# Decay exponentials of a state-space scan taken from a second table of rows in device memory

### Which function is being tuned?

```python
def ssd_chunk_scan(x, dt, a_head, bmat, cmat, s0):
    ...
    a_cs = jnp.cumsum(dt * a_head.reshape(SSD_G, e), axis=2)
    seg = a_cs[:, :, :, None] - a_cs[:, :, None, :]
    decay = jnp.exp(jnp.where(lower, seg, -jnp.inf))
    xdt = x * dt[..., None]
    cb = jnp.einsum('bclgn,bcsgn->bclsg', cmat, bmat)
    y_diag = jnp.einsum('bclsge,bcsgep->bclgep', cb[..., None] * decay, xdt)
    ...
    y_off = jnp.einsum('bclgn,bcgepn,bclge->bclgep', cmat, s_in, jnp.exp(a_cs))
    y = (y_diag + y_off).reshape(bsz, n, SSD_H, SSD_P)
```

### What was edited?

The exponential of the cumulative sums is taken once, on the 64-row transposed table, and stored as a second table in device memory (`grow_rows`). In the scan the factor is fetched as broadcast rows into buffers of its own (`ce`, one for each latent tile), and GpSimd multiplies those by C. ScalarE's exponentials of `rowb` are gone. The output matmuls no longer read `rowb`, so its refill waits for the clamp of VectorE instead of for the outputs, and there are three such buffers in place of four. A `ce` buffer is refilled for the next head group when the output matmuls that read it are done. Two skip-weight buffers move into memory of finished work, with one wait ahead of their first write.

```diff
--- before.py
+++ after.py
@@ -61,7 +61,7 @@
 O_BANK = 5
 MOD_BANK = 7
 MOD_SLOTS = 2 * SPL
-ROWS, SEGS = 4, 3
+ROWS, SEGS = 3, 3
 LOW_STEPS = 4
 TINY = 1e-36
 CBM_BANK = 6
@@ -435,6 +435,7 @@
         mw = Map(mz.at)
         kcum = mw.put("kcum", [2, P])
         acsT = mw.put("acsT", [NTOK])
+        growT = mw.put("growT", [NTOK])
         cv = mw.put("cv", [2, 388])
         ct = mw.put("ct", [2, 388])
 
@@ -446,7 +447,9 @@
         s1 = (s1a, s1b)
         pf = mk.put("pf", [512])
         rowb = mk.put("rowb", [ROWS, 2, 512])
-        dskip = [mk.put("dskip0", [P]), mk.put("dskip1", [P]),
+        ce = mk.put("ce", [TILES - 1, 2, 512])
+        spare = Map(dts_at + 5 * TILES * 64 * 4, dts_at + 7 * TILES * 64 * 4)
+        dskip = [spare.put("dskip0", [P]), spare.put("dskip1", [P]),
                  nc.alloc_sbuf_tensor_at("dskip2", [P, P], F32, offset=dts_at)]
         mh = Map(low, free)
         seg = mh.put("seg", [SEGS, 2, 512])
@@ -475,6 +478,7 @@
         dec_at = [bank[CBM_BANK + 1][:, NTOK + 64 + 32 * dr:NTOK + 96 + 32 * dr] for dr in range(2)]
 
         acs_dram = nc.dram_tensor("acs_rows", [64, NTOK], F32).ap()
+        grow_dram = nc.dram_tensor("grow_rows", [64, NTOK], F32).ap()
         h_dram = [nc.dram_tensor(f"h_rows{layer}", [NTOK, D], F32).ap() for layer in range(DEPTH)]
         y_dram = [nc.dram_tensor(f"y_rows{layer}", [MAX_BLOCKS * P, D], F32).ap() for layer in range(DEPTH)]
 
@@ -540,13 +544,14 @@
         dt_by_dve, dt_by_act, dt_ready, acs_out, rowb_in = (
             sem("dt_by_dve"), sem("dt_by_act"), sem("dt_ready"), sem("acs_out"),
             [sem(f"rowb_in{i}") for i in range(ROWS)])
+        ce_in, acs_kept = [sem(f"ce_in{i}") for i in range(TILES - 1)], sem("acs_kept")
         pads_ready, conv_ready, conv_out = sem("pads_ready"), sem("conv_ready"), sem("conv_out")
         wdt_ready, xw_ready, s0_in, s0_decayed, pf_out = (
             sem("wdt_ready"), sem("xw_ready"), [sem("s0_in0"), sem("s0_in1")], sem("s0_decayed"),
             sem("pf_out"))
-        seg_clamped, seg_exp, seg_masked, row_exp, ce_ready, dskip_ready, y_ready = (
-            sem("seg_clamped"), sem("seg_exp"), sem("seg_masked"), sem("row_exp"), sem("ce_ready"),
-            sem("dskip_ready"), sem("y_ready"))
+        seg_clamped, seg_exp, seg_masked, ce_ready, dskip_ready, y_ready = (
+            sem("seg_clamped"), sem("seg_exp"), sem("seg_masked"), sem("ce_ready"), sem("dskip_ready"),
+            sem("y_ready"))
         ysq_ready, ysq_added, yn_ready, yhi_ready, ylo_ready = (
             sem("ysq_ready"), sem("ysq_added"), sem("yn_ready"), sem("yhi_ready"), sem("ylo_ready"))
         stores, log_done = sem("stores"), sem("log_done")
@@ -688,6 +693,14 @@
                                  acs_dram[r:r + 4, t * P:(t + 1) * P].partition_broadcast(P)).then_inc(
                         rowb_in[n % ROWS], 16)
 
+            def fetch_growth(hg, t):
+
+                for dr in range(2):
+                    r = dr * 32 + 4 * hg
+                    sp.dma_start(ce[:, t - 1, dr, :].rearrange("p (h l) -> p h l", h=4),
+                                 grow_dram[r:r + 4, t * P:(t + 1) * P].partition_broadcast(P)).then_inc(
+                        ce_in[t - 1], 16)
+
             def fetch_state(hg):
                 if hg >= 2:
                     finished(sp, JOB[f"y{hg - 2}_2"])
@@ -695,17 +708,24 @@
                 sp.dma_start(s0[:, hg % 2, :].rearrange("p (r c) -> p r c", r=2),
                              inp["s0T"][:, :, hg * 256:(hg + 1) * 256]).then_inc(s0_in[hg % 2], 16)
 
-            sp.wait_ge(acs_out, 16)
+            sp.wait_ge(acs_out, 32)
             sp.wait_ge(conv_out, 24)
             fetch_rows(0)
             fetch_rows(1)
+            fetch_growth(0, 1)
             fetch_state(0)
+            fetch_rows(2)
+            fetch_growth(0, 2)
             for n in range(TILES * 2 * SSD_G):
                 hg, t = divmod(n, TILES)
+                if n + ROWS < TILES * 2 * SSD_G:
+                    sp.wait_ge(seg_clamped, 2 * n + 2)
+                    fetch_rows(n + ROWS)
                 if n >= 2:
-                    finished(sp, JOB[f"y{(n - 2) // TILES}_{(n - 2) % TILES}"])
-                if n + 2 < TILES * 2 * SSD_G:
-                    fetch_rows(n + 2)
+                    done_hg, done_t = divmod(n - 2, TILES)
+                    finished(sp, JOB[f"y{done_hg}_{done_t}"])
+                    if done_t and done_hg + 1 < 2 * SSD_G:
+                        fetch_growth(done_hg + 1, done_t)
                 if t == 1:
                     taken(sp, JOB[f"st{hg}_0"])
                     for dr in range(2):
@@ -843,11 +863,9 @@
             weighted_x(0, 1)
             for hg in range(2 * SSD_G):
                 for t in range(1, TILES):
-                    n = TILES * hg + t
+                    pool.wait_ge(ce_in[t - 1], 32 * (hg + 1))
                     for dr in range(2):
-                        i = (hg * 2 + t - 1) * 2 + dr
-                        pool.wait_ge(row_exp, i + 1)
-                        e4 = rowb[:, n % ROWS, dr, :].rearrange("p (h l) -> p h l", h=4)
+                        e4 = ce[:, t - 1, dr, :].rearrange("p (h l) -> p h l", h=4)
                         pool.tensor_tensor(
                             e4, e4, bc[:, 4 + hg // 2, t * P:(t + 1) * P].unsqueeze(1).to_broadcast([P, 4, P]),
                             ALU.mult).then_inc(ce_ready, 1)
@@ -1276,9 +1294,11 @@
             split_to("xsw0")
             n = JOB["csT"]
             finished(act, n)
+            act.activation(growT[0:64, :], bk(n)[0:64, 0:NTOK], ACT.Exp)
             took(act.copy(acsT[0:64, :], bk(n)[0:64, 0:NTOK]), n)
             taken(act, n)
             act.dma_start(acs_dram, acsT[0:64, :]).then_inc(acs_out, 16)
+            act.dma_start(grow_dram, growT[0:64, :]).then_inc(acs_out, 16)
             act.wait_ge(dt_by_dve, 3)
             act.activation(dts[:, 7, :], dts[:, 7, :], ACT.Ln).then_inc(dt_by_act, 1)
             conv_step(6)
@@ -1331,6 +1351,7 @@
                     ins.then_inc(hi_done, 1)
 
             bias3 = dts[:, 7, :].rearrange("p (t d) -> p t d", t=TILES)
+            act.wait_ge(acs_kept, 1)
             skip_weights(0)
             gate_out(XCH - 2)
             finished(act, JOB["z15"])
@@ -1349,11 +1370,6 @@
                             ins = act.activation(part, part, ACT.Exp,
                                                  bias=bias3[:, t, h:h + 1], scale=1.0)
                         ins.then_inc(seg_exp, 1)
-                    if t < TILES - 1:
-                        act.wait_ge(seg_clamped, 2 * (n + 1) + 2)
-                        for dr in range(2):
-                            act.activation(rowb[:, (n + 1) % ROWS, dr, :], rowb[:, (n + 1) % ROWS, dr, :],
-                                           ACT.Exp).then_inc(row_exp, 1)
                     if t == 0:
 
                         if hg:
@@ -2009,6 +2025,7 @@
             for dr in range(2):
                 step(dve.tensor_copy(dec_at[dr], dec3[:, 1 + dr, 32 * dr:32 * dr + 32]))
             settle()
+            dve.sem_inc(acs_kept, 1)
             dve.wait_ge(kssd_in, 32)
 
             def masked_cb(g):
@@ -2654,7 +2671,7 @@
                             for p_ in range(2):
                                 i = 2 * c + p_
                                 o = dr * 256 + i * 64
-                                terms.append((p_, st[:, o:o + 64], rowb[:, n % ROWS, dr, i * P:(i + 1) * P]))
+                                terms.append((p_, st[:, o:o + 64], ce[:, t - 1, dr, i * P:(i + 1) * P]))
                     for j, (p_, lhs, rhs) in enumerate(terms):
                         ins = pe.matmul(dst[64 * p_:64 * p_ + 64, c * P:(c + 1) * P], lhs, rhs,
                                         start=False, stop=j >= len(terms) - 2, skip_group_check=True)
```

### Where does the old version spend its time?

One profiled execution on the slowest core, in us unless ns is written; L12 is line 12 of the kernel. 1 busy time (PEld: TensorE's weight loads), 2 busy tenths in 40 slices (PEclk: granted clock), 3 DMA queues, 4 the chain that ended last, 5 costly groups with the idle time before them and its releaser, 6 DMA issues.

```text
span 1158.2 us, 16832 instructions
## 1 busy us (share of the span) xinstructions
PE 1065.1 (92%) x5726; PEld 835.6 (72%) x5726; DVE 674.9 (58%) x1124; ACT 644.0 (56%) x1155; POOL 312.5 (27%) x265
## 2 busy tenths in 40 slices
PE   5899998899899999999799999978878989999997
PEld 1785654446857888887499999957767976778885
DVE  1432663434355999996565640177766134798994
ACT  2523432445245887886555452398775424588880
POOL 0520920003202000001436655655556600100000
PEclk9899999999988999999899999998898999899999
DMA  9643527993139999995323333476630304999973
GB/s 385 237 182 145 200 109 284 423 420 132 64 114 358 411 411 411 411 409 199 140 73 113 110 111 143 148 214 188 189 119 1 145 1 161 378 412 410 411 311 128
DMA packets 86368, 266.71 MB, mean 230 GB/s; under 512 B 7329, under 2 KB 39585, under 8 KB 73249
## 3 DMA queue, kind: packets, MB, share of 16 engines
q1 hardware_dynamic: 78496, 243.30, 55.6%
q0 software_dynamic: 2880, 12.58, 2.9%
q10 hardware_dynamic: 4928, 10.01, 2.4%
HBM read 245.68 MB, written 15.47 MB: 225 GB/s over the span
## 4 chain that ended last, share of the span: by engine, by line
PE 71%; ACT 8%; DMA 8%; DVE 7%; POOL 3%; issue 2%; SPq 0%; ACTq 0%; POOLq 0%; DVEq 0%
PE bank L2117 16%; PE bank L2118 16%; PE bank L2119 16%; PE bank L2141 3%; PE bank L2401 3%; POOL wlo L736 2%; PE bank L2203 2%; ACT seg L1349 2%; PE bank L2659 2%; DMA h_blk<-h_rows,tok_of 2%; DMA modb<-modb 1%; PE bank L2376 1%; ACT whi L883 1%; DMA rowb<-acs_rows 1%; DMA modw<-wide_mods 1%
## 5 line engine op out<-in xcount | busy, mean ns | idle before, releaser
L736 POOL TENSOR_TENSOR wlo<-raw,whi 128x512 fp32r<-128x512 f32 x152 | 201.0, 1356 | 264.7 <-ACT whi L883 258.9
L2117 PE MATMUL bank<-hhi,whi 128*128 128x384 f32 (+1 forms) x504 | 176.9, 351 | 12.9 <-DVE hlo L1471 9.5
L2118 PE MATMUL bank<-hlo,whi 128*128 128x384 f32 (+1 forms) x504 | 173.3, 344 | 0.0
L2119 PE MATMUL bank<-hhi,wlo 128*128 128x384 f32 (+1 forms) x504 | 173.0, 343 | 0.0
L1849 DVE TENSOR_TENSOR wlo<-raw_more,whi 128x1024 fp32r<-128x1024 f32 x108 | 128.7, 1222 | 14.4 <-ACT whi L1146 12.9
L1849 DVE TENSOR_TENSOR wlo<-raw,whi 128x1024 fp32r<-128x1024 f32 x108 | 128.2, 1221 | 10.3 <-ACT whi L1146 8.1
L1146 ACT CAST whi<-raw_more 128x1024 fp32r<-128x1024 f32 x108 | 111.5, 1049 | 29.6 <-PE bank L2119 25.4
L1146 ACT CAST whi<-raw 128x1024 fp32r<-128x1024 f32 x108 | 111.5, 1053 | 22.6 <-PE bank L2119 12.3
L2117 PE MATMUL bank<-whi,blk_hi 128*128 128x512 f32 x288 | 115.1, 400 | 0.0
L2118 PE MATMUL bank<-wlo,blk_hi 128*128 128x512 f32 x288 | 113.8, 395 | 0.0
L2119 PE MATMUL bank<-whi,blk_lo 128*128 128x512 f32 x288 | 113.7, 395 | 0.0
(11 more groups left out here) (355 smaller groups left out, 1996.6 us busy)
## 6 DMA issues: line engine op xcount, KB each, us to landing
raw<-stream SPq DMA_DIRECT2D x56, 1024.0 KB, 4.8
raw<-experts SPq DMA_DIRECT2D x108, 512.0 KB, 11.4
raw_more<-experts SPq DMA_DIRECT2D x108, 512.0 KB, 11.3
modw<-wide_mods SPq DMA_DIRECT2D x37, 1024.0 KB, 12.5
rowb<-acs_rows SPq DMA_DIRECT2D x48, 256.0 KB, 5.2
shared<-shared SPq DMA_DIRECT2D x6, 1024.0 KB, 6.1
h_next<-h_blk SPq DMA_DIRECT2D x9, 512.0 KB, 10.6
y_rows<-y_sb ACTq DMA_DIRECT2D x9, 512.0 KB, 6.7
```

The source lines that it names most:

```text
L736: ins = pool.tensor_tensor(wlo[:, q % SPL, w], raw[:, pos % RAW, w], whi[:, q % SPL, w].bitcast(F32), ALU.subtract)
L2117: pe.matmul(dst, whi_, xhi_, start=first, stop=False)
L2118: pe.matmul(dst, whi_, xlo_, start=False, stop=False)
L2119: return pe.matmul(dst, wlo_, xhi_, start=False, stop=last)
```

### How fast was the old version?

| | us |
|---|---|
| time, median of 3 runs | 1159.76 |
| lowest and highest run | 1157.36, 1160.84 |
| span of the profiled execution | 1158.2 |
| TensorE busy in the span | 1065.1 (92%) |
| VectorE busy | 674.9 (58%) |
| ScalarE busy | 644.0 (56%) |
| GpSimd busy | 312.5 (27%) |

### What was predicted before the run?

The prediction took the scan's 13.75 us round per head group as the bound: 8 us saved by removing row exponentials, less 4 us for fuller queues, the table free, so 4 us saved and 1156 us, range 1146 to 1168 us.

### What happened to the run time?

The kernel now needs 1.4% more time.

| | before | after |
|---|---|---|
| time, median, us | 1160.3 | 1176.54 (1176.1 to 1177.3) |
| ratio to before, 95% interval | | 1.0142 (1.0119 to 1.0164) |
| profiled span, us | 1158.2 | 1174.3 |
| scan: first segment exponential to last gating, us | 757.9 to 863.8: 105.9 | 762.7 to 879.6: 116.9 |
| what follows the scan, us | 294.4 | 294.7 |

The change made the kernel slower by 1.4%. (1160.3 us is the median of four runs, the three of the table before and one more.) In the two profiled executions 11.0 us of the 16.1 us lie inside the scan and 4.8 us ahead of its start; nothing lies behind it. (How much of the 4.8 us belongs to the change is asked in the first experiment.)

What follows compares the result with a forecast made beforehand.

Steps and rivals of the forecast that it cites:

- The removal: Scan: removing all 32 row exponentials from ScalarE shortens each head group's round by about 1 us, some 8 us over eight.
- rows asked for earlier: Scan: rows for the clamp are requested earlier, which should end most of the short waits for them; no size given.
- The amount of traffic: Scan: 28 added broadcasts at 0.97 us each add 27 us, giving 91 us of transfers in about 98 us.
- What the traffic does: Scan: fuller queues lengthen each landing and take about half of the 8 us gain, leaving 4 us saved.
- The way to the other side: Scan: a refill round of 14.8 us replaces 13.75 us, giving 1168 us; slower by over 0.3% had chance 0.30.
- The one-time table: Ahead of the scan: the one-time exponential and store lie under the projections and cost nothing.

Runs made afterwards that it cites:

- the first experiment: Kernel before plus only the exponential of the transposed sums and its store to a second table that nothing reads: 1163.06 us against 1161.55 us, ratio 1.0014.

### Why was the prediction wrong?

**The main cause.** The change fetches 8.4 MB more through the transfer engines, in 32 broadcasts of 256 KB, nearly all of them during the scan, and that costs more than ScalarE's exponentials did. With those 32 broadcasts added to the kernel before, into a buffer that nobody reads, and besides them only one weight load moved later, the kernel took 1175.96 us against 1161.55 us, 14.4 us more. With the changed kernel fetching the factors for the first head group alone it took 1158.26 us; with all eight fetched, 1176.54 us.

**The removal, right in its size, not shown in its mechanism.** I put the row exponentials at about 1 us a head group, 8 us in all, because only one of the two pairs lay on the path. With the factors fetched once the scan fell from 105.9 to 98.6 us, 7.3 us. But TensorE idled as long as before in that scan (20.7 against 20.1 us); what fell was its busy time for the same matmuls, 77.9 against 85.8 us, at a granted clock of 0.97 instead of 0.89. How much of the gain belongs to the exponentials stays open, and that the sizes agree may be luck. I also said that rows asked for earlier would end most of VectorE's short waits for them. They did not: 6.5 us of such waits before, 6.3 us after.

**The amount of traffic, right.** I took 0.97 us of queue time for each broadcast and 91 us for the scan's transfers. The traces show 1.0 us and 96 us (82.5% of 116.9 us).

**What the traffic does, wrong; this is the step that failed.** I compared 91 us of transfers with 98 us of arithmetic, found that it fits, and charged 4 us for longer landings. The loss from fetching was 18 us (1158.26 to 1176.54 us), or 19.5 us where each kernel is set against its own runs of the kernel before (3.3 us faster and 16.2 us slower): four to five times that. Busy time that fits into a stretch does not make a scan that fits. The transfers are not one stream that may run at leisure: the rows of each step and the factors of each tile are wanted at a set time, all lie in one line of issues, and the queues were already busy 62% of the scan. With the added traffic the rows landed after 6.6 us in place of 5.1 us. The waits that the changed kernel has (53.3 us of GpSimd for factors, 34.7 us of ScalarE for TensorE's states) had no term in my sum; the first stood only in the case for the other side, below.

**The clock, missing from the sum.** Of the 18.3 us between the scan with the factors fetched once and that of the change, 8.4 us are longer idling of TensorE and 9.9 us longer busy time for the same 965 matmuls, at a granted clock of 0.87 instead of 0.97. Whether the waits brought the lower clock with them is not shown. With the unread broadcasts added to the kernel before, TensorE was busy 2.4 us less and idle 13.2 us more than without them: the late landings cost time without any help of the clock.

**The way to the other side, right about the round and short in its price.** I named a new round as the strongest way to a slower kernel: outputs free the factor buffer, the refill lands, GpSimd multiplies, the next outputs run, 14.8 us in place of 13.75 us and 1168 us in all. The mean round was 15.0 us, which is partly luck, as the single rounds took 10.8 to 18.3 us. The chain itself is in the trace: in five of the seven rounds after a refill TensorE's outputs start 0.1 us behind GpSimd's second multiply of the factors, and in one followed from refill to refill the pieces make 14.4 us. But I counted a loss of 1.05 us for each group from a round of 13.75 us, where the mean before was 13.2 us, so the same mechanism should have given 1159.8 + 8 x 1.6 = 1173 us. And the round is not the cause by itself. With a second set of factor buffers, which takes the refill out of the round, the kernel took 1177.65 us, and VectorE's wait for rows grew from 6.3 to 27.4 us. With 28 of the 32 factor fetches of the changed kernel issued by ScalarE it took 1177.07 us. With the second set of buffers and 24 of the fetches issued by ScalarE it took 1169.51 us, 7 us of the 16 us given back. So the refill round and the queue of fetches behind one another hid each other. That the rest is late landings is argued from the waits for rows (19.1 us of VectorE) and not shown by a run that takes them away.

**The one-time table, open.** I said that computing and storing the table costs nothing. Added alone to the kernel before it gave 1163.06 against 1161.55 us, ratio 1.0014 with 0.9995 to 1.0033 as interval. The 3.5 us that I read from one pair of traces ahead of that run are neither confirmed nor excluded: scans of kernels without the table start up to 4.5 us apart, and on average they start 3.4 us earlier (three traces) than those with it (eight).

**What of the transfers costs most, partly open.** At equal bytes, and with the refill round in place, two layouts help: four times longer packets (2 KB in place of 512 B) gave 1169.18 us, and both directions in one instruction of 512 KB gave 1162.75 us. The second halves the instructions and also lets one landing complete a pair; with only the unread traffic merged, in the kernel before, it took 1171.81 us in place of 1175.96 us, which the intervals do not separate. So neither packets nor bytes are the whole cause, and how much the number of instructions does is not settled. Whether the transfer engines lose time between instructions, or the gain of 14 us is all from pairs that land together, was not separated.

### What carries over to other kernels?

Before a recomputation is turned into a fetch, price the fetch by the queue's share in that very stretch, and do not stop at "it fits": at 62% busy before and 85% with the added broadcasts, 34 us more of queue time cost 14 us of the kernel, although no engine computed with what came. Count which engines wait for something from that queue, since traffic that nobody waits for delays the traffic that somebody does. Where broadcasts are needed, lay the table out so that all rows that are wanted together come in one instruction and in long packets; and if lifting one suspected bound gives nothing, lift two together before calling it innocent. And before a gain or a loss is put down to instructions removed or added, compare TensorE's busy time and granted clock over the same matmuls.

### What did the runs show of the hardware?

- A broadcast of table rows to 128 partitions in packets of 512 B cost 1.0 us of the transfer engines for 256 KB in this scan. The stretch moved 222 GB/s, while slices of the profile with weight loads reach 411 GB/s. The Trainium skill, page "DMA: Bandwidth & Descriptors", section "Specifications", puts the smallest transfer for full rate at 512 B. The trace agrees only in part: the queue moved 268 KB per busy us with the 512 B packets and 292 KB with those of 2 KB.
- Instructions of 512 KB landed 6.2 to 6.8 us after their issue, those of 256 KB after 6.0 to 6.6 us in the kernel that splits them: there the landing of one instruction hardly depended on its size. With only the unread traffic merged it did, by medians of 7.7 us for 512 KB beside 6.3 us for 256 KB.
- Time in which SyncE issues is by itself no sign that SyncE is the bound. It issued during 97.6 of 116.9 us; with 28 of those issues moved to ScalarE it issued during 78.2 us and the kernel was no faster (1177.07 us). With two sets of factor buffers a like move took the kernel from 1177.65 to 1169.51 us.
- The same 965 matmuls of the scan kept TensorE busy 77.9 us at a mean granted clock of 0.97 and 89.9 us at 0.86.
